# Output projection of a hybrid decoder layer: tile 1's first half ahead of the first remainder, half-tile weight remainders moved to VectorE, eight turnings of x moved

**Profile.** The page is one execution under the profiler, slowest core; times in us unless marked ns, Lnnn a source line. Parts: engine busy times, 40 slices in busy tenths (PEclk is TensorE's granted clock), DMA queues, the critical chain, the costliest instruction groups (busy, mean ns, idle before and its releaser), DMA issues.

```text
span 1854.2 us, 36926 instructions
## 1 busy us (share of the span) xinstructions
PE 1735.7 (94%) x16061; PEld 1233.7 (67%) x16061; DVE 713.8 (38%) x1500; ACT 482.6 (26%) x877; POOL 209.6 (11%) x296
## 2 busy tenths in 40 slices
PE   5689999999989999899999999999999999999997
PEld 2268779988866666699766656556565565655655
DVE  1145554465672554634322233222332223322334
ACT  3044333344541211344311111111111111111114
POOL 1000000011027882234000000000000000000000
PEclk8789999999999999999999999999999999999997
DMA  9989785585388779355799999999999999999993
GB/s 363 420 293 336 280 319 154 174 288 153 118 315 321 304 298 382 118 167 217 295 380 429 430 428 432 433 434 430 427 436 430 430 431 432 435 430 431 431 428 133
DMA packets 114007, 629.76 MB, mean 340 GB/s; under 512 B 9252, under 2 KB 77276, under 8 KB 82143
## 3 DMA queue, kind: packets, MB, share of 16 engines
q1 hardware_dynamic: 108030, 608.45, 81.3%
q0 software_dynamic: 5120, 17.44, 2.8%
q10 hardware_dynamic: 754, 2.33, 0.4%
HBM read 618.65 MB, written 9.56 MB: 339 GB/s over the span
## 4 chain that ended last, share of the span: by engine, by line
PE 75%; DMA 20%; DVE 3%; ACT 1%; issue 1%; POOL 0%; POOLq 0%; SPq 0%; ACTq 0%; DVEq 0%
PE pb L2880 19%; DMA ring<-in_w_exp_up 12%; PE pb L2895 7%; PE pb L2216 7%; PE pb L2217 6%; PE pb L2859 6%; PE pb L2218 6%; DMA ring<-in_w_ada 3%; PE pb L2136 3%; PE pb L2869 2%; PE pb L2870 2%; PE pb L2157 1%; DMA pj<-in_w_ada 1%; DMA ring<-in_w_ada_final 1%; PE pb L2563 1%
## 5 line engine op out<-in xcount | busy, mean ns | idle before, releaser
L2880 PE MATMUL pb<-ring,pj 128*64 128x256 f32 x4064 | 462.2, 381 | 24.8 <-DMA ring<-in_w_exp_up 24.8
L2880 PEld LDWEIGHTS pb<-ring,pj 128*64 128x64 f32 x4064 | 284.0, 137 | 189.1 <-DMA ring<-in_w_exp_up 37.2
L2216 PE MATMUL pb<-ht_parts,ring_parts 128*128 128x264 f32 x1056 | 309.2, 293 | 10.7 <-DVE ring_parts L1402 6.2
L2217 PE MATMUL pb<-ring_parts 128*128 128x264 f32 x1056 | 301.8, 286 | 0.0
L2218 PE MATMUL pb<-ring_parts 128*128 128x264 f32 x1056 | 301.2, 285 | 0.0
L2895 PE MATMUL pb<-ring,pj 128*64 128x512 f32 x1024 | 226.0, 594 | 0.9 <-ACT pj L1245 0.9
L2216 PEld LDWEIGHTS pb<-ht_parts,ring_parts 128*128 128x128 f32 x1056 | 201.6, 191 | 27.6 <-issue 15.9
L2002 DVE TENSOR_TENSOR pj_parts<-pb,pj_parts 64x512 fp32r<-64x512 f32 x128 | 88.1, 688 | 305.5 <-ACT pj_parts L1254 303.5
L2217 PEld LDWEIGHTS pb<-ring_parts 128*128 128x128 f32 x1056 | 201.8, 191 | 0.0
L2218 PEld LDWEIGHTS pb<-ring_parts 128*128 128x128 f32 x1056 | 200.5, 190 | 0.0
L1402 DVE TENSOR_TENSOR ring_parts<-ring,ring_parts 128x2048 fp32r<-128x2048 f32 x50 | 114.6, 2292 | 172.5 <-ACT ring_parts L840 172.4
(11 more groups left out here) (492 smaller groups left out, 1930.2 us busy)
## 6 DMA issues: line engine op xcount, KB each, us to landing
ring<-in_w_exp_gate SPq DMA_DIRECT2D x31, 4096.0 KB, 16.8
ring<-in_w_exp_up SPq DMA_DIRECT2D x30, 4096.0 KB, 17.1
ring<-in_w_exp_down SPq DMA_DIRECT2D x34, 2048.0 KB, 13.5
ring<-in_w_ada SPq DMA_DIRECT2D x32, 2048.0 KB, 15.1
ring<-in_w_exp_down SPq DMA_DIRECT2D x15, 4096.0 KB, 18.4
ring<-in_w_in SPq DMA_DIRECT2D x24, 2048.0 KB, 9.4
pj<-in_w_ada SPq DMA_DIRECT2D x32, 1024.0 KB, 7.8
ring<-in_w_ada_final SPq DMA_DIRECT2D x16, 2048.0 KB, 12.9
```

The costliest lines, as they stand in the source:

```text
L2216: pe.matmul(out, hi[:, k, :], ht_lo[:, k, :], start=(k == 0), stop=False)
L2217: pe.matmul(out, lo[:, k, :], ht_hi[:, k, :], start=False, stop=False)
L2880: last = pe.matmul(pb[bank][SLOT * h:SLOT * h + SLOT, e * 256:(e + 1) * 256], xg[:, k, SLOT * e:SLOT * e + SLOT], w[:, k, h * 256:(h + 1) ...
```

**Timings so far.**

| what | value |
|---|---|
| median of 3 runs (lowest, highest) | 1854.41 us (1854.3, 1858.97) |
| the profiled execution's own time, span | 1855.92 us, 1854.2 us |
| TensorE matmul busy | 1735.7 us, 94% |
| VectorE, ScalarE, GpSimd busy | 713.8, 482.6, 209.6 us |
| TensorE busy in 762 to 773 us, 11 us long | 6.33 us |
| TensorE busy in 773 to 790 us, 17 us long | 14.56 us, granted clock 0.82 |
| VectorE subtraction for a whole weight tile (L1847) | 2.29 us |
| state store issued by GpSimd (L746, two) | 785.39 us, 1.47 us |
| share of the DMA engines in 841 to 900, 900 to 925 us | 0.51, 0.87 |

**Reference program.**

```python
# per layer; x is 256 prompt tokens and 8 sample tokens of 2048 channels
h = rmsnorm(x, norm_mix[l]) * (1.0 + sc1) + sh1
mix, s_g, s_r, s_s = token_mixers(h, ...)      # two head groups; ends with:
#   y = (y - mu) * lax.rsqrt(var + RWKV_GN_EPS) * rwkv_gn_w + rwkv_gn_b
#   o_rwkv = (y + bonus).reshape(B, T, RWKV_WIDTH) * g
#   out = jnp.concatenate([o_gla, o_rwkv], axis=-1) @ w_out
x = x + gt1 * mix
h = rmsnorm(x, norm_ffn[l]) * (1.0 + sc2) + sh2
x = x + gt2 * hier_moe(h, ...)                 # router, then 32 experts of three matrices
```

**Change tried.** ScalarE makes the high part of the third tile (t = 2) in halves, the first as soon as tile 0's blocks 0 to 11 are done (a new semaphore step, out_part). VectorE makes the remainder of tile 1's second half (before: GpSimd) and of tile 2's first half, each ahead of one of its two activation remainders. TensorE does tile 1's blocks 0 to 7 ahead of its wait for the first activation remainder, turns x four times before the tiles and four times before its wait for the second remainder (before: twice, and two in each of tiles 2 to 8; now two in each of tiles 2 to 5). Tile 2 is done in halves with the first logits between them. GpSimd issues the state store at k = 4 of its loop rather than ahead of it.

```diff
--- before.py
+++ after.py
@@ -81,7 +81,7 @@
         ONCE = {
             "pe_step": (
                 "cT_ps vec_ps shs_ps gl_ps gz_ps vs_ps kd_ps ks_ps gst_ps os_ps gn_ps kn_ps sv_ps sh_rows_ps shx_ps shw_ps "
-                "ys_ps sr_ps lg_ps lgt_ps hsx_ps rk_ps cp_ps rs_ps_end rss_ps "),
+                "ys_ps out_part sr_ps lg_ps lgt_ps hsx_ps rk_ps cp_ps rs_ps_end rss_ps "),
             "act_step": (
                 "c_silu gl_hi g_ln eg kd_e vs_evac kd_evac ks_evac gst_evac gates_act "
                 "gos_evac gla_sq kk_sq gla_root kn_root rate sv_w gla_moved sv_rest sv_evac sh_rows_ev y_all bonus_in sr_evac ms_root "
@@ -729,7 +729,6 @@
             pool.wait_ge(S("gn_dve"), gn_step(NCH - 2, 2))
             out_weight_lo(1, 0, slice(0, KD))
             out_weight_lo(2, 1, slice(0, 8))
-            out_weight_lo(3, 1, slice(8, KD))
 
             assert rs_link.n == N_CONSTS + N_MASKS + 1 + N_STATE
             rlink = Chain(pool, "consts", rs_link.n)
@@ -740,12 +739,13 @@
             rlink(pool.iota(eight, pattern=[[1, NE]], base=0, channel_multiplier=0, allow_small_or_imprecise_dtypes=True))
             rlink(pool.memset(own_slot, 0.0))
             rlink(pool.tensor_copy(own_slot.rearrange("p (a s) -> p a s", a=2)[:, :, 0:NS], ident[0:NS, 0:NS].unsqueeze(1).to_broadcast([NS, 2, NS])))
-            pool.wait_ge(*once("sr_evac"))
-            for h in range(2):
-                r = slice(RD * h, RD * h + RD)
-                pool.dma_start(sr_prompt[0, 0].rearrange("(p h) i j -> h i p j", h=2)[h], sr_new[r, :, :])\
-                    .then_inc(S("state_out"), 16)
             for k in range(KD):
+                if k == 4:
+                    pool.wait_ge(*once("sr_evac"))
+                    for h in range(2):
+                        r = slice(RD * h, RD * h + RD)
+                        pool.dma_start(sr_prompt[0, 0].rearrange("(p h) i j -> h i p j", h=2)[h], sr_new[r, :, :])\
+                            .then_inc(S("state_out"), 16)
                 pool.wait_ge(S("x1"), k + 1)
                 if k >= 2:
                     pool.wait_ge(S("h2t_ps"), k - 1)
@@ -1157,12 +1157,17 @@
             for h, ts in enumerate(REST_TILES):
                 act.wait_ge(S("gn_dve"), rest_step(h + 3))
                 rest_sqrt(ts)
-            x_out(0)
+            for k in range(4):
+                x_out(k)
             act.wait_ge(S("gn_dve"), rest_step(5))
             out_hi(slice(8, 12))
-            x_out(1)
+            act.wait_ge(*once("out_part"))
+            act.wait_ge(S(f"ring_full{out_slot(1)}"), out_loads(1))
+            act.copy(w_hi[:, 1, 0:8], weight_tile(ring, out_slot(1), 0)[:, 0:8]).then_inc(S("w_hi"), 1)
             act.wait_ge(S("gn_dve"), rest_step(6))
             out_hi(slice(12, KD))
+            for k in range(4, 8):
+                x_out(k)
 
             def mid_parts(k):
 
@@ -1192,16 +1197,16 @@
                     act.copy(shs_rows, pb[SH_BANKS[b]][:, 0:P]).then_inc(S("sh_evac"), 1)
 
             for t in range(2, KD):
-                out_weight_hi(t)
+                out_weight_hi(t, slice(8 if t == 2 else 0, KD))
                 if t == 2:
                     act.wait_ge(*once("sr_ps"))
                     act.copy(sr_new, pb[6][:].rearrange("p (j n) -> p j n", n=CH)).then_inc(once("sr_evac")[0], 1)
                 mid_parts(t - 2)
                 if t >= 3:
                     mid_out(t - 3)
-                if t <= KD // 2:
-                    x_out(2 * t - 2)
-                    x_out(2 * t - 1)
+                if t < 6:
+                    x_out(2 * t + 4)
+                    x_out(2 * t + 5)
             mid_parts(KD - 2)
             mid_out(KD - 3)
             mid_out(KD - 2)
@@ -1807,6 +1812,12 @@
                 dve.wait_ge(S("gn_ps"), rest_step(h + 5))
                 dve.tensor_tensor(y8[:, ts, REST], y8[:, ts, REST], rest_sums(bank), ALU.mult).then_inc(S("gn_dve"), 1)
 
+            def out_weight_lo(n, t, ks):
+                dve.wait_ge(S("w_hi"), IN_TILES + n)
+                s, m = out_slot(t // 2), t % 2
+                dve.tensor_tensor(weight_tile(ring_r, s, m)[:, ks], weight_tile(ring, s, m)[:, ks], w_hi[:, 1 - m, ks].bitcast(F32),
+                                  ALU.subtract).then_inc(S("w_lo_d"), 1)
+
             def out_low(i):
                 ks = slice(8 + 4 * i, 12 + 4 * i)
                 dve.wait_ge(S("o_hi"), i + 2)
@@ -1825,8 +1836,10 @@
                 dve.tensor_scalar(rb[:, ts, REST], rest_sums((3, 2)[h]), 1.0 / RD, GN_EPS, ALU.mult, ALU.add)\
                     .then_inc(S("gn_dve"), 1)
             rest_finish(0, REST_TILES[0], 6)
+            out_weight_lo(3, 1, slice(8, KD))
             out_low(0)
             rest_finish(1, REST_TILES[1], 3)
+            out_weight_lo(4, 2, slice(0, 8))
             out_low(1)
             state_decay(2 * NCH - 2)
             state_decay(2 * NCH - 1)
@@ -1840,12 +1853,6 @@
                               ALU.is_lt)
             dve.memset(comb, 0.0)
             link(dve.tensor_tensor(pwt[:, NP_:NT], ident[:, 0:NS], ident[:, SLOT:SLOT + NS], ALU.add))
-
-            def out_weight_lo(t):
-                dve.wait_ge(S("w_hi"), IN_TILES + t + 2)
-                s, m = out_slot(t // 2), t % 2
-                dve.tensor_tensor(weight_tile(ring_r, s, m), weight_tile(ring, s, m), w_hi[:, 1 - m].bitcast(F32),
-                                  ALU.subtract).then_inc(S("w_lo_d"), 1)
 
             for t in range(KD):
                 dve.wait_ge(S("out_ps"), t + 1)
@@ -1857,7 +1864,7 @@
                 link(dve.tensor_tensor(tmp_s, b[:, NP_:NT], mod[:, M_GT1, t, 1:COND], ALU.mult))
                 dve.tensor_tensor(xt[:, t, NP_:NT], xt[:, t, NP_:NT], tmp_s, ALU.add).then_inc(S("x1"), 1)
                 if t + 2 < KD:
-                    out_weight_lo(t + 2)
+                    out_weight_lo(t + 5, t + 2, slice(8 if t == 0 else 0, KD))
             for c, bank in enumerate(MS_BANKS):
                 m = P if c != TC else NS
                 dve.wait_ge(S("ms_ps"), 2 + c)
@@ -2738,8 +2745,8 @@
             rest_gate(3, REST_TILES[1])
             pe.wait_ge(S("late_in"), 32)
             pe.wait_ge(S("ck_sadd"), 2 * NCH)
-            x_turn_again(0)
-            x_turn_again(1)
+            for k in range(4):
+                x_turn_again(k)
 
             def out_tile(t, first=0, end=KD):
                 return project(pb[t % 4][:, 0:NT], w_hi[:, 1 - t % 2], weight_tile(ring_r, out_slot(t // 2), t % 2), first, end)
@@ -2748,12 +2755,14 @@
             pe.wait_ge(S("ada_mod"), 8)
             pe.wait_ge(S("w_lo"), IN_TILES + 1)
             out_tile(0, 0, 8)
-            pe.wait_ge(S("out_lo"), 2)
-            out_tile(0, 8, 12)
             pe.wait_ge(S("w_lo"), IN_TILES + 2)
             out_tile(1, 0, 8)
-            pe.wait_ge(S("w_lo"), IN_TILES + 3)
+            pe.wait_ge(S("out_lo"), 2)
+            out_tile(0, 8, 12).then_inc(once("out_part")[0], 1)
+            pe.wait_ge(S("w_lo_d"), 1)
             out_tile(1, 8, 12)
+            for k in range(4, 8):
+                x_turn_again(k)
             pe.wait_ge(S("out_lo"), 3)
 
             def mid_logits(k):
@@ -2783,11 +2792,11 @@
                     last.then_inc(S("ms_ps"), 1)
 
             for t in range(KD):
-                if 2 <= t <= KD // 2:
-                    x_turn_again(2 * t - 2)
-                    x_turn_again(2 * t - 1)
+                if 2 <= t < 6:
+                    x_turn_again(2 * t + 4)
+                    x_turn_again(2 * t + 5)
                 if t >= 2:
-                    pe.wait_ge(S("w_lo_d"), t - 1)
+                    pe.wait_ge(S("w_lo_d"), t if t == 2 else t + 1)
                 if t >= 4:
                     pe.wait_ge(S("x1"), t - 3)
                 if t == KD - 1:
@@ -2798,16 +2807,20 @@
                     pe.wait_ge(S("xT_evac"), 2 * KD)
                     pe.wait_ge(S("x1"), KD - 2)
                     mid_sums(sq_acc, True)
-                out_tile(t, 12 if t < 2 else 8 if t == KD - 1 else 0).then_inc(S("out_ps"), 1)
+                if t == 2:
+                    out_tile(t, 0, 8)
+                    pe.wait_ge(*once("sr_evac"))
+                    mid_logits(0)
+                    mid_turn(0)
+                    pe.wait_ge(S("w_lo_d"), 3)
+                out_tile(t, 12 if t < 2 else 8 if t in (2, KD - 1) else 0).then_inc(S("out_ps"), 1)
                 if t == 0:
                     pe.wait_ge(S("ck_s"), 2 * NCH)
                     for j in ALL:
                         for r in HEADS:
                             last = pe.matmul(pb[6][r, j * CH:(j + 1) * CH], st[r, j, :], ceye[r, :], start=True, stop=True)
                     last.then_inc(once("sr_ps")[0], 1)
-                if t == 1:
-                    pe.wait_ge(*once("sr_evac"))
-                if 1 <= t < KD - 1:
+                if 2 <= t < KD - 1:
                     mid_logits(t - 1)
                     mid_turn(t - 1)
             def sh_turn(b):
```

**Estimate beforehand.** TensorE was taken as bound by waits for the last tokens' norm, then its own matmuls. Tile 2 ending 5.4 us earlier plus 1.3 from turnings gave a 6.6 us lead; forecast 1848.3 us, range 1846.7 to 1850.6.

**Outcome.** The edit hardly moved the run time (-0.47%).

The changed kernel took 1847.09 us (median of 7 runs, 1843.26 to 1853.12) against 1855.45 us for the kernel before (7 runs, 1850.65 to 1860.55): ratio 0.9953, 95% interval 0.9934 to 0.9972, about 8.4 us less.

The account below looks back on a forecast made before the run.

Parts of the forecast that it names:

- 5.4 and 1.3: Us saved on TensorE: tile 2 ending near 790.7 instead of 796.1, and tiles 6 to 8 losing their turnings.
- The norm should not move: VectorE's halved subtraction, about 1.15 us, fits its 1.15 us wait for ScalarE before each remainder, leaving the norm's timing unchanged.
- The second activation remainder as the new bound: TensorE is bound by VectorE's second remainder landing at 779.42; 11.3 us of work follow, ending tile 2 near 790.7.
- Tile 1's first half into TensorE's first wait: Tile 1's first eight blocks, 24 matmuls of about 2.9 us, go into TensorE's 4.51 us wait for the first remainder.
- The wait for GpSimd's sample column: TensorE's 2.16 us wait goes, included in the 5.4: column issued ahead of the state store, needed only mid tile 2.
- Half clock: On TensorE around the output tiles, the second stretch at half clock goes, its gain included in the 5.4 us.
- the fall feared in the quiet time at 776 to 778 us: TensorE does little between 776.7 and 779.4; if the clock falls there, 1.7 us are given back (1849.5).
- Turnings out of tiles 6 to 8: On TensorE, tiles 6 to 8 lose their turnings: 3 x 0.44 = 1.3 us more saved.
- The lead reaches the end: Expert loads are released by the output tiles, so the lead of 6.6 us should reach the kernel's end.

**Why the prediction was right, and which step failed.**

The forecast was 1848.3 us (1846.7 to 1850.6) from 1854.41. Measured were 1847.09 against 1855.45, ratio 0.9953 (0.9934 to 0.9972): 8.4 us less where 6.1 were forecast. That the time itself lies only 1.2 us below the forecast is partly luck, as the median of the kernel before came out 1.04 us higher with seven runs than with three. The forecast's own parts, 5.4 and 1.3, give 6.7 (written as 6.6); no term was named for the 0.5 us between that and 6.1. In the traces the stretch around the change, from the last y to the scaled tokens, went from 133.68 to 125.61 us, 8.07 less; both numbers came again within 0.1 us in a second execution of each kernel.

**The main cause** is that TensorE's two waits ahead of and among the first output tiles, 4.51 us for the norm and 2.16 us for GpSimd, were shortened or filled, and that with them two stretches at half clock went, 3.4 us each. Four parts give 8.0 of the stretch's 8.07 us: 1.83 the norm's second remainder landing earlier, 2.16 the second wait gone, about 2.7 the clock (sized in the kernel before with one move alone, told below), 1.32 turnings taken out of tiles 6 to 8. This is an account of the timelines; no run took the four apart one by one. Three of the four were forecast. Around the output tiles the granted clock was 1.00 in every variant run, with first waits of up to 2.37 us, so no single part of the change is needed for the 2.7.

**What was not forecast** is why the norm came earlier: GpSimd no longer makes the remainder of tile 1's second half while VectorE is in the norm. That subtraction and a 72-column VectorE operation collided: the operation took 2415 ns where it takes 281 to 288 undisturbed, and the four in a row 3.59 us in place of 1.41. TensorE stood for the norm, so it stood longer. The kernel before with this move alone took 128.82 us for the stretch: 4.86 of the 8.07 us, of which 2.14 are the earlier norm and 2.7 the clock, which stayed at 1.0. The changed kernel with the subtraction back on GpSimd took 127.43 us, 1.82 more, with one operation at 2425 ns and the four at 3.57 us again. So the move is worth 4.86 us by itself and 1.82 on top of the rest, and 6.25 us come without it; the two sizes differ because the rest of the change keeps the clock up too. The timed medians (1852.85 us with the move alone, 1848.91 with it undone, intervals overlapping) do not separate sizes this small; the stretches do.

The Trainium skill, "SBUF — State Buffer", section "SBUF: two separate sides", describes this: VectorE and GpSimd share a pair of ports under an exclusive lock, which a VectorE operation with two SBUF inputs contends for with a GpSimd operation that reads SBUF, and the one that comes second stands until the other has finished. The trace agrees. The blocked operation, with two inputs in SBUF, ran from 767.03 to 769.45 us and GpSimd's subtraction from 766.95 to 769.36, while the reciprocal just ahead, with one input, took 1.95 us beside GpSimd's second subtraction and 1.95 later without one. The changed kernel keeps a piece of it: the first of its four operations took 796 ns, up to the end of GpSimd's second subtraction, which is why the four still take 1.41 us and not the 0.91 of the second half. No run moved that one.

Point by point:

- **"The norm should not move": this step failed.** VectorE's remainders were forecast to stay where they were, because a half weight remainder of 1.15 us fits the wait of 1.15 us. The first one (1.22 us) does fit, but its work left GpSimd, and the first activation remainder landed 11.03 us after the stretch's start in place of 13.20, 2.17 earlier. The second one does not quite fit: VectorE waited 0.34 us for its high part from ScalarE, and the second activation remainder landed after 17.56 us in place of 19.39, 1.83 earlier. The 3.59 us row was in the trace of the kernel before beside a 0.91 us row of the same four operations, and was not read as a block. In the run with only the subtraction back on GpSimd the norm stood where the forecast had it, and the stretch fell by 133.68 - 127.43 = 6.25 us, near the forecast 6.6.
- **The second activation remainder as the new bound: right.** TensorE waited 0.47 us for it at 777.99. From there to the end of tile 2 it took 11.7 us (forecast 11.3), so tile 2 ended 6.75 us earlier, not 5.4.
- **Tile 1's first half into TensorE's first wait: right in kind, small in size.** Its 24 matmuls are 2.9 us, but with them behind again the stretch grew by 0.69 only, as TensorE otherwise idles ahead of the second remainder. The sum went by that bound and so did not count the 2.9.
- **The wait for GpSimd's sample column: right.** It goes by issuing the state store later and doing the first logits in the middle of tile 2. With both of these put back the wait was 1.39 us and the stretch 1.44 longer; neither was put back alone.
- **Half clock: right that it goes.** Both falls are gone in both traces of the changed kernel, and the fall feared in the quiet time at 776 to 778 us did not come. The Trainium skill, "TensorE: Matmul & The Clock Gate", Part 1: The HAM clock gate, has a gate with two rates, set by how busy the array has been; the traces show these two rates, 0.5 and 1.0.
- **Turnings out of tiles 6 to 8: right,** 1.32 us against 3 x 0.44, read from the timelines; no run put them back.
- **The lead reaches the end: right.** Behind the routing, the expert stage took 938.1 and 938.05 us in the first traces of the changed kernel and of the one before, 941.4 and 941.1 in the second, where the spans differ by 8.1 us. But an execution can give back or gain some 3 to 4 us: the first trace of the changed kernel lost 3.9 in the routing at half clock, and the second traces of both kernels were some 3 slower in the expert stage.

**What to carry to other kernels.**

When work moves from GpSimd to VectorE, price the collision as well as the free slot: look for rows of one operation and shape whose durations differ by just the length of a GpSimd operation beside them. Where filling a wait only brings TensorE sooner to the next one, the second wait's end is the bound, and the filled microseconds do not count. Judge changes of a few microseconds in a kernel whose executions differ by ten over a fixed stretch between two landmarks of each trace.

**What was not expected of the hardware.**

The stretch repeated within 0.1 us between executions, falls of the clock included, while whole executions of one kernel spread over 10 us (1843.26 to 1853.12). And the length of a wait does not settle whether the clock falls: behind 2.16 us it fell in both traces of the kernel before, behind 2.15 us at the same place it did not once the wait ahead had shrunk from 4.51 to 2.37. Which of the two, the earlier activity or the moment within the execution, decides this stays open; no run took the one apart from the other.
